# The last expert's result through a one-hot matmul, the other results gathered earlier

## The diff under test

The last expert's result is no longer stored in `yd` and gathered. It is copied to SBUF (`YL`, 96 rows), and for each tile of `H` a matmul with a matrix that has the gate where a row of the tile goes to a place of the last expert (`ONTO`) gives what is added to the rows; the result comes in PSUM, and VectorE adds it (`last_added`). The matrices are made by VectorE and transposed by TensorE during the first two experts. The down product of expert 14 is moved ahead of the gate and up products of expert 15, so that the ten gathers, which wait for fifteen stores only, can start during those products. The last down product fills 96 rows by 512 columns at a time instead of the packed form. In the second layer and the first the sums wait for both parts. Some semaphores are merged under new names (`routed`, `forget_pe`, `sp_stat`), and `h_sum` splits in `summed` (gathers added) and `h_sum` (the last expert added too).

```diff
@@ layout
+        PICKED = K8[:, 2, 0:NT * CAP].rearrange("p (t n) -> p t n", n=CAP)
+        YL = KQ4[0:CAP, :]
...
+        ONTO = [Vf[0:CAP, 8 * D - 4 * P + P * t:8 * D - 4 * P + P * t + P] for t in range(4)] + [rt["hid"][0:CAP, 0:64]]
@@ SyncE
-                    sp.wait_ge(sem("h_sum"), 1)
+                    sp.wait_ge(sem("summed"), 1)
@@ GpSimd, ahead of the ten gathers
-                    pool.wait_ge(sem(f"y_out_{j}"), 16 * NE + l * (16 * NE))
+                    pool.wait_ge(sem(f"y_out_{j}"), Y_OUT[j] * (l + 1))
...
-                            pool.wait_ge(sem("h_sum"), 1 + l * NT)
+                            pool.wait_ge(sem("summed"), 1 + l * NT)
@@ TensorE, the experts
+                def picked_tr():
+
+                    pe.wait_ge(sem("onto_step"), 1 + l * 3)
+                    for t in range(NT):
+                        r = ROWS[t]
+                        out = PS[0:CAP, 7, P * t:P * t + P] if t < 4 else PS[0:CAP, 4, FC * CAP:FC * CAP + r]
+                        mm = pe.transpose(out, PICKED[0:r, t, :], ident[0:r, 0:r])
+                    mm.then_inc(sem("onto_step"), 1)
+
+                def down_last(e, j):
+
+                    pe.wait_ge(sem("ht_ready"), e + 1 + l * NE)
+                    pe.wait_ge(sem(f"w_in_{3 * j + 2}"), 8 * e + 16 - 8 * j + l * (8 * NE))
+                    after(pe, sem("y_ready"), e + l * (NE - 1))
+                    w = W[:, 3 * j + 2, :].rearrange("p (f n) -> p f n", f=FC)
+                    for n in range(2):
+                        for f in range(FC):
+                            mm = pe.matmul(PS[0:CAP, 5 + n, :], HT96[:, f, :], w[:, f, 512 * n:512 * n + 512], start=(f == 0), stop=(f == FC - 1))
+                    mm.then_inc(sem("down_done"), 1)
+
                 x_tr(0, 0)
                 expert(0, 0)
+                picked_tr()
                 expert(1, 1)
...
                 expert(NE - 2, 0)
+                h_tr(NE - 2)
+                down(NE - 2, 0)
                 expert(NE - 1, 1, last=True)
                 h_tr(NE - 1)
-                down(NE - 1, 1)
+                down_last(NE - 1, 1)
@@ TensorE, behind the experts
+            def last_sums(l, n, bank):
+
+                t = ORDER[l][n]
+                r = ROWS[t]
+                pe.wait_ge(sem("onto_step"), 3 + l * 3)
+                for half in range(2):
+                    pe.wait_ge(sem("last_ready"), half + 1 + 2 * l)
+                    mm = pe.matmul(PS[0:r, bank + half, :], ONTO[t][:, 0:r], YL[:, 512 * half:512 * half + 512], start=True, stop=True)
+                mm.then_inc(sem("last_mm"), 1)
...
+            last_sums(0, 0, 0)
+            last_sums(0, 1, 4)
             pe.wait_ge(sem("pun_ready"), 1)
...
             project4(UQ4, (6, 7), QSLOT)
+            pe.wait_ge(sem("h_sum"), 2)
+            last_sums(0, 2, 4)
             pe.wait_ge(sem("proj_in_k"), 32)
             project4(UK4, (2, 3), KSLOT)
+            pe.wait_ge(sem("h_sum"), 3)
+            last_sums(0, 3, 4)
             pe.wait_ge(sem("f_ready"), 1)
             rows_tr(1)
+            pe.wait_ge(sem("h_sum"), 4)
+            last_sums(0, 4, 4)
             pe.wait_ge(sem("proj_in_v"), 32)
+            pe.wait_ge(sem("h_sum"), NT)
             half4(UK4, 5, VSLOT[0])
...
             moe(1)
+            for n in range(NT):
+                after(pe, sem("h_sum"), NT + 1 if n == 4 else 0)
+                last_sums(1, n, 2 * n % 8)
@@ ScalarE
+                silu(NE - 1)
                 ht(NE - 1)
-                y(NE - 1, 1)
+                act.wait_ge(sem("down_done"), NE + l * NE)
+                for n in range(2):
+                    act.activation(YL[:, 512 * n:512 * n + 512], PS[0:CAP, 5 + n, :], ACT.Copy).then_inc(sem("last_ready"), 1)
@@ VectorE, gates
+                onto = rt["e1"][:, 0:2 * NT]
+                dve.scalar_tensor_tensor(out=onto, in0=v("EC"), scalar=NE - 1.5, in1=gmf, op0=ALU.is_ge, op1=ALU.mult)
...
+                for t in range(NT):
+                    ins = dve.tensor_scalar(PICKED[:, t, :], PLACE[:, t, 0:CAP], onto[:, t:t + 1], None, ALU.mult)
+                then(ins)
+                for t in range(NT):
+                    ins = dve.scalar_tensor_tensor(out=PICKED[:, t, :], in0=PLACE[:, NT + t, 0:CAP], scalar=onto[:, NT + t:NT + t + 1],
+                                                   in1=PICKED[:, t, :], op0=ALU.mult, op1=ALU.add)
+                ins.then_inc(sem("onto_step"), 1)
@@ VectorE, the experts
                 hidden(0)
                 xt(1)
+                dve.wait_ge(sem("onto_step"), 2 + l * 3)
+                dve.tensor_copy(Vf[0:CAP, 8 * D - 4 * P:8 * D], PS[0:CAP, 7, :])
+                dve.tensor_copy(ONTO[4], PS[0:CAP, 4, FC * CAP:FC * CAP + 64]).then_inc(sem("onto_step"), 1)
@@ VectorE, the sums
-                ins.then_inc(sem("h_sum"), 1)
+                ins.then_inc(sem("summed"), 1)
+
+            def last_added(l, n, bank):
+
+                t = ORDER[l][n]
+                r = ROWS[t]
+                dve.wait_ge(sem("last_mm"), n + 1 + l * NT)
+                dve.wait_ge(sem("summed"), n + 1 + l * NT)
+                dve.tensor_tensor(H[0:r, t, :], H[0:r, t, :], PS[0:r, bank:bank + 2, :].rearrange("p a n -> p (a n)"), ALU.add)\
+                    .then_inc(sem("h_sum"), 1)
@@ VectorE, behind the first layer's experts
             combine(0, 0)
+            combine(0, 1)
+            last_added(0, 0, 0)
             rows(0)
...
-            combine(0, 1)
+            last_added(0, 1, 4)
...
             combine(0, 2)
+            last_added(0, 2, 4)
             forget_logs(0, 1)
             combine(0, 3)
+            last_added(0, 3, 4)
             forget_logs(0, 2)
             rows(1)
...
             combine(0, 4)
+            last_added(0, 4, 4)
@@ VectorE, behind the second layer's experts
-            for t in range(NT):
-                combine(1, t)
+            for n in range(3):
+                combine(1, n)
+            for n in range(NT):
+                last_added(1, n, 2 * n % 8)
+                if n < 2:
+                    combine(1, 3 + n)
```

More of the change, by code:

```diff
@@ L165 @@
 LAST = UNITS * PHASE - 1
+Y_OUT = (16 * NE, 16 * NE - 32)
 TAIL = [[(5, 0, 0, 2 * P)], [(5, 2 * P, 0, P), (6, 0, P, P)], [(6, P, 0, 2 * P)]]
@@ L375, in build @@
             at += n
-        assert at <= 8 * D
+        assert at <= 8 * D - 4 * P
+        ONTO = [Vf[0:CAP, 8 * D - 4 * P + P * t:8 * D - 4 * P + P * t + P] for t in range(4)] + [rt["hid"][0:CAP, 0:64]]
         UN = [V8[:, 0, :], V8[:, 6, :]]
@@ L465, in build @@
         LIST = [nc.dram_tensor(f"list{i}", (LISTN, 1), I32).ap() for i in range(2)]
-        YD = [nc.dram_tensor(f"yd{i}", (CAP * NE, D), F32).ap() for i in range(2)]
+        YD = [nc.dram_tensor(f"yd{i}", (CAP * (NE - 1), D), F32).ap() for i in range(2)]
         YG = [nc.dram_tensor(f"yg{i}", (P * NE, D), F32).ap() for i in range(2)]
@@ L662, in _ @@
             for ch in (1, 2, 3, 0):
-                sp.wait_ge(sem("h_sum"), ch + 1 if ch else NT)
+                sp.wait_ge(sem("summed"), ch + 1 if ch else NT)
                 load_keys(0, 0, ch)
@@ L762, in moe @@
                     pool.wait_ge(sem(f"xs_out_{j}"), (48 - 16 * j) * (l + 1))
-                pool.wait_ge(sem("slots_ready"), 1 + l * 2)
+                pool.wait_ge(sem("routed"), 3 + l * 4)
                 def gather(e, j):
@@ L785, in moe @@
                 gather(1, 1)
-                pool.wait_ge(sem("slots_ready"), 2 + l * 2)
+                pool.wait_ge(sem("routed"), 4 + l * 4)
                 for ch in range(2):
@@ L909, in forget_sums @@
                         if h % 2:
-                            mm.then_inc(sem("forget_tr"), 1)
+                            mm.then_inc(sem("forget_pe"), 1)
                 else:
@@ L920, in forget_sums @@
                             mm = pe.matmul(out, TT[:, h, P:2 * P], c("ones"), start=False, stop=True)
-                        mm.then_inc(sem("forget_mm"), 1)
+                        mm.then_inc(sem("forget_pe"), 1)
             def bandv(name, g):
@@ L990, in places @@
                     forget_sums(0)
-                pe.wait_ge(sem("picks_ready"), 1 + l * 2)
+                pe.wait_ge(sem("routed"), 1 + l * 4)
                 pe.matmul(PS[:, 7, 0:(NT + 1) * NE], c("before"), rt["A"], start=True, stop=True)
@@ L999, in places @@
                     forget_sums(1)
-                pe.wait_ge(sem("picks_ready"), 2 + l * 2)
+                pe.wait_ge(sem("routed"), 2 + l * 4)
                 for x in range(2 * NT):
@@ L1036, in h_tr @@
                     pe.wait_ge(sem("h_ready"), e + 1 + l * NE)
+                    if isinstance(e, int) and e == 0:
+                        pe.wait_ge(sem("onto_step"), 3 + l * 3)
                     after(pe, sem("ht_ready"), e + l * NE)
@@ L1048, in down @@
                     pe.wait_ge(sem(f"w_in_{3 * j + 2}"), 8 * e + 16 - 8 * j + l * (8 * NE))
-                    after(pe, sem("y_ready"), e + l * NE)
```

(71 more changed lines are left out.)

## The computation

```python
def hier_moe(x, norm_g, w_rg, w_re, w_gate, w_up, w_down):
    u = rms_norm(x, norm_g)
    ...
    gate = p_top * jax.nn.softmax(top_v, axis=-1)
    expert_id = g_sel * EXPERTS_PER_GROUP + top_i
    dense_w = jnp.sum(jax.nn.one_hot(expert_id, N_EXPERTS, dtype=jnp.float32) * gate[..., None], axis=-2)
    h = jax.nn.silu(jnp.einsum('ntd,edf->ntef', u, w_gate)) * jnp.einsum('ntd,edf->ntef', u, w_up)
    h = h * dense_w[..., None].astype(h.dtype)
    return jnp.einsum('ntef,efd->ntd', h, w_down)

# in reference(), per layer
hp = hp + hier_moe(hp, ...)
hs = hs + hier_moe(hs, ...)
```

## Baseline

| | |
|---|---|
| median of 3 runs | 1498.23 us (1497.98 to 1503.61) |
| the profiled execution, its own time | 1496.69 us |
| its span | 1494.8 us |
| TensorE matmul busy | 1326.0 us, 89% |
| VectorE busy | 499.5 us, 33% |
| ScalarE busy | 308.6 us, 21% |
| GpSimd busy | 172.4 us, 12% |
| mean DMA rate | 293 GB/s |

### Profiler output for the unedited kernel

The page is one execution under the profiler, slowest core; times in us unless marked ns, Lnnn a source line. Parts: engine busy times, 40 slices in busy tenths (PEclk is TensorE's granted clock), DMA queues, the critical chain, the costliest instruction groups (busy, mean ns, idle before and its releaser), DMA issues.

```text
span 1494.8 us, 37498 instructions
## 1 busy us (share of the span) xinstructions
PE 1326.0 (89%) x16016; PEld 1031.5 (69%) x16016; DVE 499.5 (33%) x1121; ACT 308.6 (21%) x726; POOL 172.4 (12%) x206
## 2 busy tenths in 40 slices
PE   4899999999947989898999999999996799999990
PEld 4888888888723866666674656556445788888880
DVE  2331000000037364545545766664024100000003
ACT  2121010000124131313133544444111000011010
POOL 1003000000032010111112121120000300000002
PEclk9879999999968999999999997999995899999995
DMA  8339999999989868898968997985263589999965
GB/s 237 152 135 290 386 384 384 383 381 391 377 310 312 267 202 312 307 326 284 362 238 268 313 311 255 325 282 202 83 241 134 156 328 393 396 389 387 383 256 197
DMA packets 157194, 437.94 MB, mean 293 GB/s; under 512 B 30439, under 2 KB 61224, under 8 KB 148111
## 3 DMA queue, kind: packets, MB, share of 16 engines
q1 hardware_dynamic: 108375, 367.64, 67.0%
q10 hardware_dynamic: 37744, 38.88, 7.8%
q0 software_dynamic: 10960, 29.80, 6.6%
HBM read 406.38 MB, written 30.24 MB: 292 GB/s over the span
## 4 chain that ended last, share of the span: by engine, by line
PE 51%; DMA 21%; issue 12%; DVE 5%; SPq 4%; ACT 4%; POOL 1%; ACTq 1%; POOLq 0%; DVEq 0%
DMA W<-in_w_up 17%; PE PS L1220 9%; PE PS L1030 5%; PE PS L1355 5%; PE PS L1026 4%; PE PS L1061 4%; PE PS L1056 4%; PE PS L1261 2%; PE PS L965 2%; PE PS L1299 2%; PE PS L1307 2%; PE PS L1319 2%; DMA W<-in_cache_v 1%; PE PS L1149 1%; SPq L537 1%
## 5 line engine op out<-in xcount | busy, mean ns | idle before, releaser
L1026 PE MATMUL PS<-W,KV 128*32 128x384 f32 x3072 | 344.6, 490 | 13.9 <-DMA W<-in_w_up 9.2
L1030 PE MATMUL PS<-W,KV 128*32 128x128 f32 x3072 | 347.5, 274 | 0.0
L1030 PEld LDWEIGHTS PS<-W,KV 128*32 128x32 f32 x3072 | 335.2, 111 | 1.6
L1220 PE MATMUL PS<-W 128*128 128x256 f32 x768 | 185.0, 397 | 0.7 <-ACT KV L1612 0.7
L1056 PE MATMUL PS<-W,KV 128*32 128x384 f32 x1536 | 177.7, 499 | 6.0 <-ACT KV L1524 6.0
L2033 DVE TENSOR_TENSOR KV<-KV,PS 128x384 f32<-128x384 f32 x32 | 17.7, 554 | 493.4 <-PE PS L1042 474.9
L1061 PE MATMUL PS<-W,KV 128*32 128x128 f32 (+1 forms) x1024 | 177.7, 333 | 0.0
L1220 PEld LDWEIGHTS PS<-W 128*128 128x128 f32 x768 | 149.4, 200 | 31.7 <-issue 10.5
L1026 PEld LDWEIGHTS PS<-W,KV 128*32 128x32 f32 x3072 | 142.3, 110 | 20.7 <-DMA W<-in_w_up 15.1
L2156 DVE STREAM_TRANSPOSE KV<-KV 128x1024 f32<-128x1024 f32 x128 | 154.8, 1225 | 3.7 <-DMA KV<-in_cache_k 3.7
L1061 PEld LDWEIGHTS PS<-W,KV 128*32 128x32 f32 x1024 | 103.5, 112 | 16.8 <-issue 1.0
(11 more groups left out here) (278 smaller groups left out, 1518.3 us busy)
## 6 DMA issues: line engine op xcount, KB each, us to landing
W<-in_w_gate SPq DMA_DIRECT2D x32, 2048.0 KB
W<-in_w_up SPq DMA_DIRECT2D x32, 2048.0 KB, 21.8
W<-in_w_down SPq DMA_DIRECT2D x32, 2048.0 KB, 11.5
KV<-in_cache_k SPq DMA_DIRECT2D x256, 256.0 KB, 5.4
W<-in_cache_v SPq DMA_DIRECT2D x128, 512.0 KB, 7.6
yd<-KV ACTq DMA_DIRECT2D x32, 288.0 KB, 7.0
W<-in_w_kvf SPq DMA_DIRECT2D x4, 2048.0 KB, 16.5
W<-in_w_kvf ACTq DMA_DIRECT2D x8, 1024.0 KB, 8.2
```

The source lines that it names most:

```text
L1026: pe.matmul(PS[32 * q:32 * q + 32, bank, 0:WIDE], x, w[:, k, 0:WIDE], start=(k == 0), stop=(k == KC - 1), tile_position=(0, 32 * q), skip_ ...
L1030: mm = pe.matmul(PS[CAP:P, bank, P * q:P * q + P], x, w[:, k, WIDE:FF], start=(k == 0 and q == 0), stop=(k == KC - 1), tile_position=(0, C ...
L1220: mm = pe.matmul(PS[:, b, 0:GW], XTP[:, k, t * P:t * P + P], WB[j % 2][:, k, :], start=(k == 0), stop=(k == KC - 1))
```

## On the chip

Change in run time: +0.78%.

The changed kernel took 1512.74 us, median of ten runs (1509.29 to 1522.67), the kernel before 1503.41 us in the ten runs beside it. The ratio is 1.0078, with a 95% interval of 1.0055 to 1.0102: slower by 0.8%. (The ratios in this document are taken over the single runs on record; they are not quotients of the two medians.) The profiled execution took 1507.29 us (span 1505.4 us) against 1496.69 us (span 1494.8 us) before, 10.6 us more.

The account below looks back on a forecast made before the run. The prediction took latency, not throughput, to set the pace at the end of both expert layers. Tail -10, later attention start +8 and routing +1 gave about -1 us: 1497 us, range 1487 to 1507.

Parts of the forecast that it names:

- The tail of the second layer: End of the second expert layer: store and ten gathers move under the last expert's products; about 10 us gained.
- its last step: Second layer's tail: additions of 1.3 us overlapped with ten one-hot matmuls (8.8 us), last sum near 1477.
- The forecast of 1477 us for the last sum: Second layer's tail: down product ends near 1463, then copies, one-hot matmuls and additions; last sum near 1477 instead of 1488.
- The step that failed: Behind the first layer's experts: VectorE's chain no longer runs beside the second projection; attention starts about 8 us late.
- a first sum 12 us sooner: First layer: the first sum, which followed the store of 5.06 us, comes forward by about 12 us.
- a wait of VectorE's chain of 19 us behind the second projection: First layer: value projection starts about 19 us after the second projection's end instead of 1 us.
- 2 us of matmuls: First layer, ahead of the attention: another one-hot matmul pair, 1.8 us, counted as 2.
- The way to the slower side: Stall before the value projection leaves TensorE at its lower clock, tail gains only 4 us: 1506 us; slower 0.24.
- The routing work: Routing work added by the change: costs about 1 us in all.
- A term was put at nothing: The attention itself: no change in its length entered the sum.

## Review

### Why the prediction was wrong

**The main cause of the loss** is the order of waits behind the first layer's experts. VectorE takes its work in order, and two of its additions wait for one-hot matmuls that TensorE does only after each of the two projections (queries and keys); VectorE stood idle for 8.2 and 5.1 us there. All that follows in its order (a norm, a merge, the queries' norm, the last combine, the last addition) came after the second projection instead of beside it, and the value projection waited for it 15.2 us. From the first projection to the attention it took 70.4 us instead of 46.2 us. In the kernel before, with three such waits added and none of the work, it took 60.5 us, and the kernel was slower by a ratio of 1.0104; with all the work of the change in another order it took 49.5 us, the wait was 1.4 us, and the kernel was faster than before, ratio 0.9914. So 14.3 of the 24.2 us are the waits alone, the other 9.9 us are added work, and a combine that took longer, in the chain held up by them; in the other order all this added 3.3 us to the way. As the first projection started 9.1 us sooner, the attention started 15.1 us late.

The Trainium skill, "DVE: scalar operands, raw-bit mode, write accounting and state across instructions", section 5 (Flops that outlive an instruction), calls VectorE's queue one in-order queue. The trace agrees: for 8.2 us nothing ran on VectorE while its next addition waited, although the combine behind it took 2.60 us at once afterwards.

**The tail of the second layer came out as forecast, its last step did not.** The prediction had the last sum 11 us sooner and about 10 us gained. From the copy of expert 13's result to the end it took 48.0 us instead of 59.3 us, 11.3 us less, and with the second layer changed alone the kernel was faster by a ratio of 0.9937. The last down product took 7.12 us (7.0 forecast), the two copies 1.1 us (1.2) and the ten one-hot products 8.97 us (8.8). The additions were taken to be hidden behind these products; the last addition ended 3.8 us after the last product (1494.61 to 1498.40), because VectorE had five additions and the combines of two tiles to do in order from 1487.63 on. The forecast of 1477 us for the last sum is 2.7 us later than the terms that it names add up to (1463 + 1.2 + 8.8 + 1.3), and that rest, for which it names no step, happens to come near the 3.8 us: that much of the fit is luck.

**The step that failed is the size of the first layer's loss; its mechanism was right.** The prediction took the attention to start 8 us late, from a first sum 12 us sooner, a wait of VectorE's chain of 19 us behind the second projection, and 2 us of matmuls. It started 15.1 us late. Two terms make the difference, and a third was smaller than it looks:

- The first sum came 9.0 us sooner (422.10 instead of 431.08), not 12. The first gathers ran while the DMA engines were fully busy: the first pair needed 9.4 us from the issue to VectorE's combine (404.95 to 414.37, DMA share 1.05) instead of 5.4 us (423.12 to 428.49, DMA share 0.55). And a second combine stands ahead of the addition.
- The value projection started 22.8 us after the second projection's end (447.79 to 470.55), not 19. Of the difference 3.2 us are one combine that took 5.83 us instead of 2.61 us, beside GpSimd's scaling of the next weights.
- The first value projection took 9.29 us instead of 7.03 us. TensorE had done nothing from 455.3 to 470.55 us, and its granted clock was 0.50 (1.2 GHz, the lower of its two levels) from 460 to 474 us and 1.00 from 476 us on. Of these 2.2 us only 0.6 us reached the attention's start (the first value projection began 14.2 us late, the second 14.8 us), since TensorE had waited 1.6 us between the two before. The way to the slower side that the prediction named, 1506 us by a lower clock and a tail that gains 4 us, was therefore not what happened: the clock did fall, at little cost, and the tail gained 11.3 us.

**The routing work shows no cost.** It was put at 1 us. Expert 13's result of the first layer was copied at 386.06 us instead of 386.96 us; over all profiles it was at 385.3 to 389.7 us in the four kernels with the routing work in the first layer and at 387.0 to 391.0 us in the three without. In the kernels before and after the change the chain of waits goes there through loads of the experts' weights of some 22 us each.

**A term was put at nothing.** The prediction took the attention as unchanged, and gave no reason. From its first row maximum to its last it took 485.7 us instead of 478.6 us, with the same instructions and a granted clock of 0.94 instead of 0.95. It was 485.0 to 489.9 us in four profiles of kernels with the one-hot form in the first layer and 478.6 to 481.2 us in three without. That it is more than the chance of one execution is made likely by the ten runs: the ratio of 1.0078 is 11.7 us, of which the late start and the shorter tail explain 15.1 - 11.3 = 3.8 us (an estimate, as these two are from one profile each). A late start alone does not do it (481.2 us where the waits alone made the start 17.8 us late), nor do the addresses of the DRAM tensors (489.9 us with the old sizes). What does is open.

Together: 15.1 us at the attention's start and 6.8 us up to the end of expert 13, less 11.3 us in the tail, are the 10.6 us between the two profiles. The prediction had 8, 0 and 10 there, and 1 us for the routing.

### What to carry to other kernels

Before a wait is put into an engine's order, ask what stands behind it that had run beside other work until now: with 13 us of VectorE's work held up the way to the attention grew by 24.2 us, with the same work in another order by 3.3 us. Where a small product feeds an engine that shares its order with a critical chain, give it PSUM banks that are free early and put it ahead of the long products, not behind them. The same idea can be right at one place and wrong at another: here it gained 11 us where nothing followed it and lost 15 us where a chain did.

### What the runs showed of the hardware

VectorE and GpSimd blocked each other for whole instructions. GpSimd's two scalings behind the first layer's experts, in order of time with the change:

```profile
464.08 8.46 POOL L855 TENSOR_TENSOR W<-W,gains 128x2048 f32<-128x2048 f32 x2 [23.73 <-DMA W<-in_w_kvf]
```

One of them took 3.60 us when undisturbed. VectorE's combine is two instructions of 1.3 us with two inputs in SBUF; the second was due at 464.57, after GpSimd had started, and ended at 469.09, which is 464.08 + 3.60 + 1.3 us within 0.2 us. GpSimd's pair took 8.46 us, 3.60 + 1.3 + 3.60 us within 0.1 us. The addition behind the combine, with one input in SBUF and one in PSUM, took its usual 1.22 us (from 469.18) beside GpSimd's second scaling. In the changed kernel with the old DRAM sizes the scaling again began during the combine, at 467.01, and the combine again took 5.83 us (from 466.78). The Trainium skill, "SBUF — State Buffer", section "SBUF: two separate sides", says that a VectorE instruction with two SBUF inputs and a GpSimd one that reads SBUF share a pair of ports by an exclusive lock held for the whole instruction. The trace agrees, with these numbers.
